# Router logits, token transposes, squares and splits moved between the last output blocks of a mixer layer

## The diff under test

The first three of the four pairs have their logits and their transposes issued between the output blocks: those of pair q - 1 stand between the two blocks of pair q, for q = 1, 2 and 3. Only the last pair's 4 logits and 4 transposes stand behind the last block. Scalar rounds and squares the first half of the turned tokens at the end of the mixer's program, and vector splits it after the third update of `x`; the second half is rounded, squared and split in the routing section. Scalar's first three expert weights are rounded behind the squares, and vector's first low part of an expert weight is made during the gather. All splits of the tokens now stand ahead of the branch.

```diff
--- before.py
+++ after.py
@@ -448,6 +448,27 @@
             v.tensor_copy(x[:, k - 1:k + 1, :].rearrange("p k t -> p (k t)"), banks["OC"[k // 2 % 2]]).then_inc(*done("dve", f"x_{k}"))
 
     return dict(sync=sync, tensor=tensor, vector=vector)
+
+
+def router_logits(env, pe, q):
+
+    x, rg = env["x"], env["router_gain"]
+    for k in (2 * q, 2 * q + 1):
+        for a in range(TT2):
+            mm = pe.matmul(env["banks"]["Z1"][:, a * 8:(a + 1) * 8], x[:, k, a * P:(a + 1) * P], rg[:, k, :], start=(k + a == 0),
+                           stop=(k == KD - 1), skip_group_check=True)
+            if (q, k % 2 + a) == (3, 0):
+                env["mix1_blocks"].release(mm)
+    return mm
+
+
+def router_turn(env, pe, q):
+
+    for k in (2 * q, 2 * q + 1):
+        for a in range(TT2):
+            mm = pe.transpose(env["tm_bank"](a, k // 4)[:, (k % 4) * P:(k % 4 + 1) * P], env["x"][:, k, a * P:(a + 1) * P],
+                              env["ident"])
+    return mm
 
 
 def mix_section(env, layer):
@@ -962,11 +983,25 @@
         apply("sb", sbo, "sb_out", turn_y)
         gate_products(16)
         apply("rw", gg, "rw_out")
+        def routed(q):
+
+            pe.wait_ge(*after(f"x_{q}"))
+            if q == 0:
+                take(Z1, "logits_read")
+                for bank in (BO, BC, BY, BX):
+                    take(bank, "tokens_read")
+            router_logits(env, pe, q)
+            mm = router_turn(env, pe, q)
+            if q == 1:
+                mm.then_inc(*done("pe", "p_xT_0"))
+
         for q in range(4):
             bank = bank_of[turn[0] % 2]
             turn[0] += 1
             take(bank, f"x_{q}")
             for j in range(2):
+                if layer and j and q:
+                    routed(q - 1)
                 if q + j == 0:
                     blocks.unsplit(bank[:, 0:T], merged, lambda p: pe.wait_ge(*after(f"merged_{p}")))
                     continue
@@ -1195,6 +1230,7 @@
         h_part("m_hi", "merged")
         if layer:
             hi.upto(67)
+            env["token_parts"](a, "p_xT_0", 0)
             return
         act(small[:, 16:17], C("ones", 0, 1), ACT.Sqrt)
         for q in range(4):
@@ -1547,6 +1583,9 @@
             v.wait_ge(*after(f"p_x_{q}"))
             xs = x[:, 2 * q:2 * q + 2, :]
             stt(xs, pair((P1, P0)[q % 2]), 0.5, xs, MUL, ADD, f"x_{q}")
+            if layer and q == 2:
+                for t in range(TT2):
+                    env["token_low_parts"](v, tt, 0, t)
         if layer:
             return
         if layer == 0:
@@ -1650,29 +1689,11 @@
 
     def routing_tensor(pe):
 
-        def logits(q):
-            for k in (2 * q, 2 * q + 1):
-                for a in range(TT2):
-                    mm = pe.matmul(Z1[:, a * 8:(a + 1) * 8], x[:, k, a * P:(a + 1) * P], rg[:, k, :], start=(k + a == 0),
-                                   stop=(k == KD - 1), skip_group_check=True)
-                    if k + a == 0:
-                        env["mix1_blocks"].release(mm)
-            if q == 3:
-                mm.then_inc(*done("pe", "logits"))
-
-        def turn(q):
-            for k in (2 * q, 2 * q + 1):
-                for a in range(TT2):
-                    mm = pe.transpose(tm_bank(a, k // 4)[:, (k % 4) * P:(k % 4 + 1) * P], x[:, k, a * P:(a + 1) * P], ident)
-            if q % 2:
-                mm.then_inc(*done("pe", f"p_xT_{q // 2}"))
-
-        pe.wait_ge(*after("router_gain", "mix1"))
-        for q in range(4):
-            pe.wait_ge(*after(f"x_{q}", "mix1"))
-            logits(q)
-        for q in range(4):
-            turn(q)
+        pe.wait_ge(*after("x_3", "mix1"))
+        mm = router_logits(env, pe, 3)
+        mm.then_inc(*done("pe", "logits"))
+        mm = router_turn(env, pe, 3)
+        mm.then_inc(*done("pe", "p_xT_1"))
 
         pe.wait_ge(*after("chosen"))
         pe.wait_ge(*after("rounded_ones"))
@@ -1684,27 +1705,33 @@
 
     def routing_scalar(a):
         env["expert_hi_parts"] = HiParts(env, a, MOE_AT, range(EXPERTS * EXP_BLOCKS), "moe", slots=slots)
-        env["expert_hi_parts"].upto(len(env["w_hi"]))
-        a.wait_ge(*after("x_0", "mix1"))
         a.activation(strictT, C("strictT"), ACT.Copy).then_inc(*done("act"))
         a.activation(ones, C("ones"), ACT.Copy).then_inc(*done("act", "rounded_ones"))
         a.activation(dm_exp, eps("norm").broadcast_to([P, 2]), ACT.Sqrt).then_inc(*done("act"))
-        for half in range(2):
-            a.wait_ge(*after(f"p_xT_{half}"))
-            if half == 0:
-                a.activation(htm[0][:, 0, 0:512], tm_bank(0, 0), ACT.Copy).then_inc(*done("act", "htm_hi_0_0"))
-            for t in range(TT2):
-                a.activation(squares, tm_bank(t, half), ACT.Square, accum_out=ss[:, half, t:t + 1])\
-                 .then_inc(*done("act", f"squares_{half}_{t}"))
-                a.wait_ge(*after(f"squares_{half}_{t}"))
+        token_parts(a, "p_xT_1", 1)
+        env["expert_hi_parts"].upto(len(env["w_hi"]))
         a.wait_ge(*after("token_squares"))
         a.activation(root, ss[:, 0, :], ACT.Sqrt, scale=1.0 / D, bias=eps("norm")).then_inc(*done("act", "token_root"))
         a.wait_ge(*after("parts"))
 
+    def token_parts(a, turned, half):
+
+        a.wait_ge(*after(turned))
+        for t in range(TT2):
+            a.activation(htm[0][:, t, half * 512:(half + 1) * 512], tm_bank(t, half), ACT.Copy)\
+             .then_inc(*done("act", f"htm_hi_{half}_{t}"))
+            a.activation(squares, tm_bank(t, half), ACT.Square, accum_out=ss[:, half, t:t + 1])\
+             .then_inc(*done("act", f"squares_{half}_{t}"))
+            a.wait_ge(*after(f"squares_{half}_{t}"))
+
+    env["token_parts"] = token_parts
+
     def token_low_parts(v, tt, half, t):
         c = slice(half * 512, (half + 1) * 512)
-        v.wait_ge(*(after(f"htm_hi_{half}_{t}", "moe") if half + t else after("squares_0_0", "routing")))
+        v.wait_ge(*after(f"squares_{half}_{t}"))
         tt(htm[1][:, t, c], tm_bank(t, half), htm[0][:, t, c].bitcast(F32), ALU.subtract, f"htm_lo_{half}_{t}")
+
+    env["token_low_parts"] = token_low_parts
 
     def routing_vector(v):
         def link(ins, name=None):
@@ -1719,7 +1746,6 @@
             v.scalar_tensor_tensor(out=out, in0=a0, scalar=s, in1=a1, op0=op0, op1=op1), name)
         MUL, ADD, SUB, MAX = ALU.mult, ALU.add, ALU.subtract, ALU.max
         env["expert_lo_parts"] = LoParts(env, v, MOE_AT, range(EXPERTS * EXP_BLOCKS), "moe", slots=slots)
-        env["expert_lo_parts"].upto(1)
         v.wait_ge(*after("logits"))
         link(v.tensor_copy(lg, Z1[:, 0:16].rearrange("p (a e) -> p a e", a=2)))
         iota8 = C("iota8").unsqueeze(1).broadcast_to([P, 2, 8])
@@ -1736,7 +1762,7 @@
             link(v.tensor_copy(idx[:, :, int(second)], iu[:, :, 0]))
             tt(oh, iota8, of_expert(idx[:, :, int(second)]), ALU.is_equal)
         tt(chosen, oh1, oh2, ADD, "chosen")
-        token_low_parts(v, tt, 0, 0)
+        token_low_parts(v, tt, 1, 0)
         v.wait_ge(*after("ranks"))
         link(v.tensor_reduce(most[:, 0:1], Z0[:, 16:24], AX.X, MAX))
         ts(most[:, 1:2], most[:, 0:1], CAP + 0.5, float(EXPERTS), ALU.is_gt, MUL)
@@ -1745,6 +1771,7 @@
         v.wait_ge(*after("squares_1_1"))
         tt(ss[:, 0, :], ss[:, 0, :], ss[:, 1, :], ADD, "token_squares")
         tt(dm, m2[:, :, 0], m1[:, :, 0], SUB, "gate_raw")
+        token_low_parts(v, tt, 1, 1)
 
     def sync(sp):
         load_blocks(env, sp, MOE_AT + RING, SEC_AT + RING)
@@ -1761,11 +1788,9 @@
                 pe.wait_ge(*after("sel"))
             if n >= 8:
                 pe.wait_ge(*after(f"hE_lo_{n - 8}"))
-            if n in (2, 3):
-                pe.wait_ge(*after("htm_lo_0_1"))
+            if n == 4:
+                pe.wait_ge(*after("htm_lo_1_1", "routing"))
             for part in range(2):
-                if n in (0, 4):
-                    pe.wait_ge(*after((f"htm_lo_{n // 4}_1" if part else f"htm_hi_{n // 4}_1")))
                 for a in range(TT2):
                     mm = pe.matmul(gather_banks[n % 8][:, 0:QUAD * CAP], htm[part][:, a, k * P:(k + 1) * P],
                                    sel[:, g * QUAD:(g + 1) * QUAD, a, :], start=(part + a == 0), stop=(part + a == 2))
@@ -1884,10 +1909,8 @@
 
     def scalar(a):
         hi = env["expert_hi_parts"]
-        a.activation(dm_exp, eps("norm").broadcast_to([P, 2]), ACT.Exp).then_inc(*done("act"))
-        for half, t in ((0, 1), (1, 0), (1, 1)):
-            a.activation(htm[0][:, t, half * 512:(half + 1) * 512], tm_bank(t, half), ACT.Copy)\
-             .then_inc(*done("act", f"htm_hi_{half}_{t}"))
+        a.activation(dm_exp, eps("norm").broadcast_to([P, 2]), ACT.Exp).then_inc(*done("act", "exp_table"))
+        a.wait_ge(*after("exp_table"))
         a.wait_ge(*after("gate_diff"))
         a.activation(dm_exp, dm_scaled, ACT.Exp).then_inc(*done("act", "gate_exp"))
         for n in range(2 * KD):
@@ -1939,8 +1962,6 @@
         for a in range(TT2):
```

(6 more changed lines are left out.)

## The computation

```python
def first_block(x, ...):
    for l in range(DEPTH):
        ...                                   # four mixer branches, summed into merged
        x = x + merged @ w_out[l]             # the "output blocks"
        h = _rmsnorm(x, norm_ffn[l])
        if l % 2 == 0:
            x = x + _swiglu(h, ...)
        else:
            x = x + _moe_ffn(h, router[l // 2], ...)

def _moe_ffn(h, router, w1, w3, w2):
    xt = h.reshape(T, D)
    logits = (xt @ router).astype(jnp.float32)        # 8 experts
    top_logit, top_idx = lax.top_k(logits, TOP_K)     # 2 of them
    gates = jax.nn.softmax(top_logit, axis=-1)
    ...                                               # each expert runs on the tokens that chose it
```

## The kernel as it stood

| | |
|---|---|
| time, median of 3 runs | 1425.69 us (1422.24 to 1425.77) |
| span of the profiled execution | 1420.0 us |
| TensorE matmul (PE) busy | 1397.1 us, 98% |
| TensorE weight load (PEld) busy | 1220.1 us, 86% |
| vector (DVE) busy | 1081.8 us, 76% |
| scalar (ACT) busy | 855.0 us, 60% |
| HBM read | 289.76 MB |

### Profiler output for the unedited kernel

How to read it: one execution, slowest core, us unless ns; L and a number is a source line. 1 busy time by engine, 2 the same in 40 slices (tenths; PEclk the granted TensorE clock), 3 DMA queues, 4 the chain that set the end, 5 groups by cost and what they waited for, 6 DMA issues and landing times. The chain is left out here.

```text
span 1420.0 us, 25276 instructions
## 1 busy us (share of the span) xinstructions
PE 1397.1 (98%) x10154; PEld 1220.1 (86%) x10154; DVE 1081.8 (76%) x1513; ACT 855.0 (60%) x1224; POOL 116.7 (8%) x132
## 2 busy tenths in 40 slices
PE   8999999999999999999998999999999999999999
PEld 7899899999999999998998777777777778788888
DVE  5899775765555679977575898889888988676874
ACT  4776546444444467754634777777777775447752
POOL 1047100000000002820000000000000000002000
PEclk9999999999999999999998999999999999999999
DMA  8443343445555455334343599999999998543341
GB/s 339 167 149 121 105 134 128 163 160 189 182 190 191 158 170 169 123 100 140 119 171 111 181 355 360 349 345 373 354 347 357 366 347 275 184 163 105 119 135 45
DMA packets 83526, 292.52 MB, mean 206 GB/s; under 512 B 9174, under 2 KB 13126, under 8 KB 83278
## 3 DMA queue, kind: packets, MB, share of 16 engines
q1 hardware_dynamic: 83406, 290.87, 58.6%
HBM read 289.76 MB, written 1.06 MB: 205 GB/s over the span
## 5 line engine op out<-in xcount | busy, mean ns | idle before, releaser
L402 DVE TENSOR_TENSOR ring_lo<-ring,weights_hi 128x1024 fp32r<-128x1024 f32 x345 | 426.0, 1249 | 140.6 <-ACT weights_hi L381 137.2
L381 ACT ACTIVATE weights_hi<-ring 128x1024 fp32r<-128x1024 f32 x345 | 357.7, 1055 | 160.3 <-PE bank_P L276 113.5
L274 PE MATMUL bank_P<-h_hi,weights_hi 128*128 128x256 f32 x1440 | 420.4, 292 | 1.4 <-DVE ring_lo L402 0.9
L276 PE MATMUL bank_P<-h_hi,ring_lo 128*128 128x256 f32 x1440 | 406.8, 283 | 0.0
L275 PE MATMUL bank_P<-h_lo,weights_hi 128*128 128x256 f32 x1440 | 405.6, 282 | 0.0
L274 PEld LDWEIGHTS bank_P<-h_hi,weights_hi 128*128 128x128 f32 x1440 | 272.0, 189 | 11.4 <-issue 6.9
L276 PEld LDWEIGHTS bank_P<-h_hi,ring_lo 128*128 128x128 f32 x1440 | 276.4, 192 | 0.0
L275 PEld LDWEIGHTS bank_P<-h_lo,weights_hi 128*128 128x128 f32 x1440 | 272.4, 189 | 2.3 <-issue 1.9
L275 PE MATMUL bank_P<-ring_lo,gathered_hi 128*96 128x512 f32 (+1 forms) x384 | 143.4, 374 | 0.0
L554 POOL TENSOR_TENSOR arena<-arena 128x256 f32<-128x256 f32 x98 | 93.8, 957 | 361.2 <-ACT arena L1078 348.7
L402 DVE TENSOR_TENSOR ring_lo<-ring,tokens_hi 128x1024 fp32r<-128x1024 f32 x76 | 90.4, 1216 | 0.0
(11 more groups left out here) (572 smaller groups left out, 2588.4 us busy)
## 6 DMA issues: line engine op xcount, KB each, us to landing
ring<-stream SPq DMA_DIRECT2D x541, 512.0 KB, 4.6
cst<-consts SPq DMA_DIRECT2D x1, 1520.0 KB, 16.4
arena<-x SPq DMA_DIRECT2D x2, 512.0 KB, 4.7
arena<-bias_vec SPq DMA_DIRECT2D x8, 128.0 KB, 3.0
arena<-params SPq DMA_DIRECT2D x1, 955.5 KB, 6.3
out<-arena SPq DMA_DIRECT2D x3, 256.0 KB, 2.1
arena<-params SPq DMA_DIRECT2D x2, 256.0 KB, 11.0
arena<-bias_vec SPq DMA_DIRECT2D x8, 64.0 KB, 2.8
```

The costliest lines, as they stand in the source:

```text
L274: pe.matmul(out, hi, x_hi, start=start, stop=False, skip_group_check=True)
L276: return pe.matmul(out, lo, x_hi, start=False, stop=stop, skip_group_check=True)
L381: a.activation(self.slots[i % len(self.slots)], env["ring"][:, slot, :], ACT.Copy)\
L402: v.tensor_tensor(env["ring_lo"][:, slot, :], env["ring"][:, slot, :], self.slots[i % len(self.slots)].bitcast(F32), ALU.subtract).then_in ...
```

## On the chip

About level: a run takes 0.23% more time than it did.

The changed kernel takes 1427.09 us (median, 1425.15 to 1431.32) against 1424.91 us (1421.29 to 1426.43) for the kernel before on the same chips: ratio 1.0023, 95% interval [1.0016, 1.0030]. The ratio is not that of the two medians, which differ by 2.18 us; 0.0023 of 1424.91 us is 3.3 us, and the means of the two sets, 1427.55 and 1424.19 us, differ by 3.4 us.

What follows compares the result with a forecast made beforehand. TensorE was taken to bound the kernel over the last output blocks: logits 2.2 us later, moved splits nearly cancelling, first gather 1.7 to 2.9 us later with nothing given back, so 1428.0 us, range 1423.5 to 1432.

Steps and rivals of the forecast that it cites:

- the sum up to the logits: Last output blocks to vector's logit read: 4.0 us added, then 0.9 and 0.9 us instead of 3.6 us; logits 2.2 us later.
- the first gather: Start of the gather behind routing: it and the expert stage behind it start 1.7 to 2.9 us later.
- nothing behind gives it back: Expert stage: its late start of 1.7 to 2.9 us is not recovered, as the expert weights' ring is full by then.
- the moved split cancels: Routing: 0.7 us split added before the branch nearly cancels the 0.70 us one removed before the gather; up to 0.6 us to win.
- the choice of experts and the ranks keep their length: Routing between the logits and the gather: choice of experts, ranks and branch take as long as before.
- The strongest way to the other side: Before the gather: TensorE's 6.3 us wait hangs on splits behind the branch; removal saves 5 us, 3 us net, giving 1422.8 us.

## Looking back

### Why the prediction was right, and where it was wrong

The forecast was 1428.0 us, slower by 2.3 us, in a range of 1423.5 to 1432 us. The kernel took 1427.09 us against 1424.91 us; the medians differ by 2.18 us, and the ratio of 1.0023 stands for 3.3 us. The direction and the sum up to the logits were right. That the forecast came out so close owes something to luck: the first gather, on which it rests, came 3.41 us later and not the 1.7 to 2.9 us forecast, and stretches behind it are longer in the traces too.

**The main cause.** The change makes the router's logits later, because TensorE was never idle between the output blocks. The 12 logit matmuls and 12 transposes put there lengthen the path, while before they ran behind the last block, the logits over the last update of x and the transposes over vector's choice of experts. Counted from the first pair's update of x, vector reads the logits at 22.76 us instead of 20.39 us, 2.37 us later. The changed kernel without two of vector's moves (its last split of the tokens put behind the selection matrix again, its first low part of an expert weight made ahead of the gather) took 1427.33 us, 1.0019 [1.0010, 1.0029] of the time before; the kernel before with those two moves alone took 1423.83 us, 1.0000 [0.9990, 1.0009]. With each of those transposes issued four times the logits came another 3.95 us later and the kernel took 1431.11 us, 1.0048 [1.0031, 1.0065]. One run doesn't show it: with the third pair's logits and transposes put back behind the last block the logits came 1.28 us earlier, and the kernel still took 1427.06 us; its interval [1.0010, 1.0032] has room for the gain, no more. TensorE's clock stays a candidate for a part of the 3.3 us (last section).

**Right: the sum up to the logits.** It said that the work between the blocks costs its full length, 4.0 us, that the last update of x is exposed for 0.9 us, and that the logits come 2.2 us later. The last x update came 3.87 us later, TensorE waited 0.85 us for it, and the logits were 2.37 us late.

**Right: that nothing behind gives it back.** The expert stage starts late by what routing is late. The transposes issued four times show it: 3.95 us more at the logits, 0.0025 more in the ratio, 3.6 us. In the traces the rest of the kernel, from the second expert block on, is no shorter for it: 620.2 us before, 621.6 us after, 620.3 us with the transposes four times.

**Wrong: that the moved split cancels.** A split is 0.7 us of vector, which makes the low parts of a quarter of the turned tokens. The forecast set the split that vector now runs ahead of the branch against the one that goes from between the selection matrix and the gather. The second had cost nothing: TensorE's first gather matmul comes 5.0 us behind vector's last work ahead of the branch in the kernel before, and with that split gone it is still 5.1 us. Most of this is TensorE's own branch instruction, 3.71 us in the kernel before and 3.75 us in the one after. So the split ahead of the branch is simply added. With it put just behind the branch, ahead of the selection matrix, the gather came 10.44 us after the logits instead of 11.44 us, though the matrix then ended only 0.35 us before the gather instead of 1.4 us; 0.34 us of that gain is a shorter branch. The profile had named the split as what ended TensorE's wait; that is inferred from what came last before it, and here it was not the cause.

The forecast also let the choice of experts and the ranks keep their length. They grew by about 0.3 us: vector waits 0.45 us instead of 0.19 us for the rank matmuls. In the kernel before these came close behind the transposes, and all but the first ran at a granted clock of 1.00; now TensorE idles 3.0 us ahead of them, the clock has fallen to 0.50, and the last record lasts 0.35 us instead of 0.25 us.

So the first gather came 3.41 us later (2.37 + 1.04) and not 1.7 to 2.9 us. How much of this 1.04 us reaches the end stays open: the kernel before with only the two moves of vector, whose gather also came 11.44 us after the logits, gave a ratio of 1.0000, and its interval allows up to 1.3 us.

**Missed: vector inside the gather.** The first low part of an expert weight, 1.22 us, went from a place where vector waited to the tenth gather step. There it made the next ones late, and the expert's first blocks took 6.22 us instead of 5.79 us; with the low part put ahead of the gather's loop they took 5.79 us again. It is 0.43 us, too little for the time to resolve.

**The strongest way to the other side fell.** It was that TensorE's wait of 6.3 us before the gather hangs on the splits behind the branch. They are gone, and the wait is 7.0 us.

### What to carry to other kernels

Work moved ahead into a stretch where its engine never idles is not hidden, it is added; look instead for the engine's waits behind the stretch (here 0.9 us before the last logits, and vector's choice of experts) and leave the work there. Where all engines meet ahead of a branch, what the last one does there is added, while TensorE's own branch (3.7 us here) can hide what the others do behind it. When single terms are near what the time resolves, read the stretches from the trace and multiply the suspected cost until the time must show it.

### What the runs showed of the hardware that had not been expected

**TensorE's branch.** In all eight traces the first gather matmul comes 4.6 to 5.4 us after vector's last work ahead of the branch, while from the end of the selection matrix it is 0.35 to 1.75 us. Vector itself goes on 1.7 us behind the branch. Most of TensorE's time is its branch instruction (line 230, one on each engine; PEldq is TensorE's sequencer, DVEq vector's; min, median and max in ns, then when it starts). The kernel before, then the kernel after:

```profile
L230 DVEq COMPARE_BRANCH  x1: 67/67/67, 772.7 to 772.7; - x1
L230 PEldq COMPARE_BRANCH  x1: 3706/3706/3706, 772.7 to 772.7; - x1
...
L230 DVEq COMPARE_BRANCH  x1: 67/67/67, 777.5 to 777.5; - x1
L230 PEldq COMPARE_BRANCH  x1: 3746/3746/3746, 777.5 to 777.5; - x1
```

On TensorE it takes 3.33 to 4.07 us over the eight traces, on the other engines 0.05 to 0.07 us. The Trainium skill, page "Runtime: NRT & Kernel Launch", section "Instruction fetch mechanics", says that a taken branch to a target outside the pages at hand makes the engine fetch that page by DMA before it goes on. The traces agree: between 770 and 778 us of the kernel before, the DMA engines carried nothing but instructions (queue, kind: packets, MB, share):

```profile
q8 instruction: 2, 0.03, 1.9%
q14 instruction: 2, 0.02, 0.8%
```

In each of the eight traces a packet of 16 KB on q8 starts 0.9 to 1.1 us after TensorE's branch began. It took 0.88 to 1.62 us, and the branch 2.4 to 2.5 us more than its packet every time. So the branch's length follows the packet's, and with it the column from the logits to the gather moves by up to 0.7 us from one execution to another. No run changed what is fetched.

**TensorE's clock in busy stretches of short matmuls.** Stretches of the kernel before (columns: us, busy time of PE, PEld, DVE, ACT and POOL with counts, granted clock, DMA share, GB/s):

```profile
776.00:782.00 6.00, 5.42 (x22) 5.46 (x23) 4.64 (x15) 2.53 (x6) 0.00 (x0) 0.66 0.01 3
782.00:790.00 8.00, 8.00 (x46) 7.92 (x45) 7.14 (x12) 6.56 (x12) 0.00 (x0) 1.00 0.01 2
...
796.00:806.00 10.00, 10.00 (x71) 8.21 (x71) 5.73 (x8) 5.78 (x8) 0.00 (x0) 1.00 0.61 193
```

And of the kernel after:

```profile
776.00:782.00 6.00, 0.54 (x2) 0.57 (x3) 2.82 (x6) 1.69 (x3) 0.00 (x0) 0.50 0.02 5
782.00:788.00 6.00, 6.00 (x24) 6.00 (x23) 3.34 (x10) 2.80 (x5) 0.00 (x0) 0.62 0.01 3
...
802.00:812.00 10.00, 10.00 (x57) 8.49 (x57) 2.99 (x5) 3.22 (x4) 0.00 (x0) 0.66 0.35 109
```

The gather starts at the lower of two levels (0.50 of 2.4 GHz, so 1.2 GHz) in both, and reaches the full one 3.55 us after its start in the kernel before and 5.06 us after it in the kernel after; two records of the gather take 0.64 us there and 0.36 us at the full one, so by estimate the 1.51 us more at the lower level cost 0.7 us, and the gather measures 13.65 us instead of 13.06 us. But in the kernel after the clock also falls in the stretch of the 32 short slot-weight matmuls and the 16 transposes behind them, where TensorE is never idle (10.00 of 10 us busy); from the first slot weight to the next expert block it is 6.31 us there and 4.35 us in the kernel before, where the clock stayed at 1.00. The kernel before shows such a fall elsewhere: from 766.47 us on, in the middle of its 16 transposes right behind the logits, they are 0.21 us apart instead of 0.11 us, with TensorE busy all the while.

The trace of the kernel before with only vector's two moves shows the fall in the slot weights as well, so it is no mark of the late logits; that kernel is not slower than the one before, but the traced execution was its slowest. How often the fall happens in the kernel before was not traced, and how much of the 3.3 us it makes is open. It is hardly all of it: over all executions whose mean granted clock is on record, the changed kernel took 1426.3 us at 0.993 (8 executions) against 1424.4 us (30), 1427.4 us at 0.992 (8) against 1423.6 us (8), and 1430.4 us at 0.990 (4) against 1425.4 us (4), so 1.9 to 5.0 us more at the same clock.
